# A 31-tap depthwise convolution: three whole channel tiles on TensorE, two time steps per matrix

## The edit

Tiles 5, 6 and 7 now go to TensorE whole, and no tile is shared; VectorE keeps tiles 0, 2 and 4, ScalarE and GpSimd keep 1 and 3. A PE tile is worked in two halves of 64 channels. The gate writes even time steps to 64 partitions of `feed` and odd ones to the other 64, so that one 128x128 matrix (four 64x64 diagonals of taps) does two taps on two time steps at once; a half is 16 float32 matmuls of 128 columns. The taps come in by four small transfers in the first stage, TensorE transposes them into `pair_taps`, GpSimd multiplies the matrices out during the dense layers and writes them to HBM, and they are loaded back through the ring of raw buffers, ahead of the second projection's weights. The first two units of these weights are now split behind the convolution: ScalarE does one after `copy_half(3)` and one after `copy_half(5)`, VectorE does one behind the normalisation and one between its second and third subtraction. ScalarE copies each half with the bias; the transposes put odd time steps first, and the SiLU puts them back in order.

```diff
-OWN_TAPS = [CONF_K] * 4 + [29, 8, 20, 1]
-SHARED = [c for c in range(KD) if OWN_TAPS[c] < CONF_K]
-PE_TAPS = [(c, tap) for c in SHARED for tap in range(OWN_TAPS[c], CONF_K)]
-DIAGS = 8
+DVE_TILES, MADE_TILES, PE_TILES = [0, 2, 4], [1, 3], [5, 6, 7]
+HALVES = 2 * len(PE_TILES)
+SHIFTS = (CONF_K + 1) // 2
+TAP_ROWS = CONF_K + 2
...
-DVE_ORDER = tap_order(0, [0, 18, 33, 44])
-MADE_ORDER = tap_order(1, [0, 15, 29, 30])
+DVE_ORDER = tap_order(DVE_TILES, [0, 18, 33])
+MADE_ORDER = tap_order(MADE_TILES, [0, 15])
...
         def load(sp, k, src, turn=0):
-            if k >= RAW:
+            if isinstance(turn, int) and U_PW2 <= RAW * turn + k < U_PW2 + RAW:
+                sp.wait_ge(half_done, RAW * turn + k - U_PW2 + 1)
+            elif k >= RAW:
                 sp.wait_ge(lo_done, RAW * turn + k - RAW + 1)
...
+                    sp.wait_ge(rows_zeroed, 1)
+                    first = PE_TILES[0] * P
+                    spread = tap_rows.rearrange("r (q s c) -> r q s c", q=HALVES, s=2)
+                    for odd in range(2):
+                        sp.dma_start(spread[1 - odd:CONF_K + 1 - odd, :, odd, :],
+                                     od_w_dw[0][:, first:].rearrange("r (q c) -> r q c", q=HALVES)).then_inc(taps_in, 16)
+                        sp.dma_start(spread[CONF_K + 1:TAP_ROWS, :, odd, :],
+                                     od_b_dw[0:1, first:].rearrange("r (q c) -> r q c", q=HALVES)).then_inc(taps_in, 16)
...
+            for q in range(HALVES):
+                k = U_PW2 + q
+                sp.wait_ge(lo_done, k - RAW + 1)
+                for b in range(2):
+                    sp.wait_ge(mats_out[b], 16 * 2 * (q + 1))
+                sp.dma_start(raw[:, k % RAW, :], mats[q]).then_inc(landed[k % RAW], 16)
...
             pool.wait_ge(xs_ready, 8)
             load_row(od_norm_mix[0:1, :])
+            for n in range(4 * HALVES):
+                q, i = n // 4, n % 4
+                if n >= 2:
+                    pool.wait_ge(mats_out[n % 2], 16 * (n // 2))
+                pool.tensor_tensor(mat_ring[:, n % 2, :].rearrange("p (i c) -> p i c", i=8),
+                                   pair_ident[:, :].unsqueeze(1).to_broadcast([P, 8, P // 2]),
+                                   pair_taps[:, q, 8 * i:8 * (i + 1)].unsqueeze(2).to_broadcast([P, 8, P // 2]),
+                                   ALU.mult).then_inc(mats_made, 1)
+                pool.wait_ge(mats_made, n + 1)
+                pool.dma_start(mats[q][:, 512 * i:512 * (i + 1)], mat_ring[:, n % 2, :]).then_inc(mats_out[n % 2], 16)
...
-            for n, (c, tap) in enumerate(PE_TAPS):
-                if n >= DIAGS:
-                    act.wait_ge(diag_used, n - DIAGS + 1)
-                act.activation(diag[:, n % DIAGS, :], ident, ACT.Copy,
-                               scale=vecT[:, c, V_DW + tap:V_DW + tap + 1]).then_inc(diag_ready, 1)
-                if n >= DIAGS and n % 2:
-                    make_products(1)
+            make_products(4)
+            copy_sum(0)
+            make_products(8)
+            copy_half(0)
+            copy_half(1)
             make_products(len(MADE_ORDER) - made[0])
+            copy_sum(2)
+            copy_half(2)
+            copy_half(3)
+            tick(U_PW2 - 2)
+            copy_half(4)
+            copy_sum(4)
+            copy_half(5)
+            tick(U_PW2 - 1)
...
+            def gate_tile(c):
+                j, m = c // 2, c % 2
+                bank = 4 + 2 * (j % 2)
+                if c in PE_TILES:
+                    for half in range(2):
+                        at = slice(64 * half, 64 * (half + 1))
+                        for odd in range(2):
+                            every = slice(T * m + odd, T * (m + 1), 2)
+                            ins = dve.scalar_tensor_tensor(feed[64 * odd:64 * (odd + 1), 2 * (c - PE_TILES[0]) + half, PAD // 2:],
+                                                           ps[at, bank, every], vecT[at, c, V_BA:V_BA + 1],
+                                                           sg[j % 2][at, every], ALU.add, ALU.mult)
...
             for j in range(N_PW1 // 2):
-                tick(U_PW1 + 2 * j)
+                last = j == N_PW1 // 2 - 1
+                if not last:
+                    tick(U_PW1 + 2 * j)
                 if j:
                     conv_taps(18 * j - 9, 9)
-                tick(U_PW1 + 2 * j + 1)
+                if not last:
+                    tick(U_PW1 + 2 * j + 1)
                 dve.wait_ge(sg_done, 2 * (j + 1))
...
-                conv_taps(18 * j, 9)
-            conv_taps(18 * j + 9)
...
+            conv_taps(18 * j)
...
+            tick(U_PW2 - 2)
             for j in range(4):
+                if j == 2:
+                    tick(U_PW2 - 1)
                 dve.wait_ge(z_hi, j + 1)
...
-            for n, (c, tap) in enumerate(PE_TAPS):
...
-                pe.matmul(shared_sum(c), diag[:, n % DIAGS, :], glu[:, c, tap:tap + T],
-                          start=first, stop=tap == CONF_K - 1).then_inc(diag_used, 1)
+            def half_tile(q):
+                k = U_PW2 + q
+                if q % 2 == 0:
+                    pe.wait_ge(glu_done, PE_TILES[q // 2] + 1)
+                pe.wait_ge(landed[k % RAW], 16 * (k // RAW + 1))
+                for n in range(SHIFTS):
+                    ins = pe.matmul(half_sum(q), raw[:, k % RAW, P * n:P * (n + 1)], feed[:, q, n:n + P],
+                                    start=n == 0, stop=n == SHIFTS - 1)
+                ins.then_inc(half_done, 1)
...
+            for q in range(HALVES):
+                if q == 4:
+                    pe.wait_ge(half_copied, 2)
+                if q == 5:
+                    pe.wait_ge(pool_step, len(POOL_ORDER))
+                    pe.wait_ge(conv_copied, 2)
+                    pe.wait_ge(half_copied, 4)
+                    for t in range(TT):
+                        for c in range(4):
+                            ins = turn_tile(c, t)
+                        ins.then_inc(conv_turned, 1)
+                    for t in range(TT):
+                        for p in range(4):
+                            turn_half(p, t)
+                half_tile(q)
+            pe.wait_ge(conv_copied, 3)
+            for t in range(TT):
+                turn_tile(4, t)
+            pe.wait_ge(half_copied, 5)
+            for t in range(TT):
+                turn_half(4, t)
+            pe.wait_ge(half_copied, 6)
+            for t in range(TT):
+                turn_half(5, t).then_inc(conv_turned, 1)
```

More of the change, by code:

```diff
@@ L32, with tap_order @@
 PAD = CONF_K - 1
-OWN_TAPS = [CONF_K] * 4 + [29, 8, 20, 1]
-SHARED = [c for c in range(KD) if OWN_TAPS[c] < CONF_K]
-PE_TAPS = [(c, tap) for c in SHARED for tap in range(OWN_TAPS[c], CONF_K)]
-DIAGS = 8
-def tap_order(odd, start):
-    tiles = range(odd, KD, 2)
-    steps = [(start[i] + tap, c, tap) for i, c in enumerate(tiles) for tap in range(OWN_TAPS[c])]
+DVE_TILES, MADE_TILES, PE_TILES = [0, 2, 4], [1, 3], [5, 6, 7]
+SLICED = 5
+HALVES = 2 * len(PE_TILES)
+SHIFTS = (CONF_K + 1) // 2
+FEED = (T + PAD) // 2
+TAP_ROWS = CONF_K + 2
+def tap_order(tiles, start):
+    steps = [(start[i] + tap, c, tap) for i, c in enumerate(tiles) for tap in range(CONF_K)]
     return [(c, tap) for _, c, tap in sorted(steps)]
-DVE_ORDER = tap_order(0, [0, 18, 33, 44])
-MADE_ORDER = tap_order(1, [0, 15, 29, 30])
+DVE_ORDER = tap_order(DVE_TILES, [0, 18, 33])
+MADE_ORDER = tap_order(MADE_TILES, [0, 15])
 POOL_ORDER = [(c, tap) for c, tap in MADE_ORDER if tap]
@@ L66 @@
 DENSE = U_PW2 + N_PW2
+assert HALVES == RAW and P * SHIFTS == UNIT
 CHUNKS = FE // 512
@@ L161, in build_program @@
         gnorm_row = sb("gnorm_row", [P, P])
-        diag = sb("diag", [P, DIAGS, P])
+        mat_ring = sb("mat_ring", [P, 2, 512])
+        pair_taps = sb("pair_taps", [P, HALVES, TAP_ROWS])
+        pair_ident = sb("pair_ident", [P, P // 2])
         prod = xs[:, :, :].rearrange("p t (i n) -> p (t i) n", n=T)
@@ L180, in build_program @@
         up_p = [work[:, 1536 + 512 * i:2048 + 512 * i] for i in range(3)]
-        glu = work[:, 0:KD * (T + PAD)].rearrange("p (c t) -> p c t", c=KD)
-        dwc = work[:, 2304:4352].rearrange("p (c t) -> p c t", c=KD)
+        glu = work[:, 0:SLICED * (T + PAD)].rearrange("p (c t) -> p c t", c=SLICED)
+        feed = work[:, SLICED * (T + PAD):KD * (T + PAD)].rearrange("p (q u) -> p q u", q=HALVES)
+        dwc = work[:, 2304:2304 + SLICED * T].rearrange("p (c t) -> p c t", c=SLICED)
+        halves = work[:, 2304 + SLICED * T:4352].rearrange("p (q u) -> p q u", q=HALVES)
+        tap_rows = mat_ring[0:TAP_ROWS, :, :].rearrange("p b n -> p (b n)")[:, 0:P * HALVES]
         sg = [work[:, 4352:4864], work[:, 4864:5376]]
@@ L203, in build_program @@
         tile_done = sem("tile_done")
-        diag_ready = sem("diag_ready")
-        diag_used = sem("diag_used")
+        rows_zeroed = sem("rows_zeroed")
+        taps_in = sem("taps_in")
+        taps_turned = sem("taps_turned")
```

(101 more changed lines are left out.)

## What the kernel has to compute

```python
def causal_depthwise_conv(x, w):
    K, C = w.shape                       # K = CONF_K = 31, C = 1024
    return lax.conv_general_dilated(
        x, w[:, None, :].astype(x.dtype), window_strides=(1,), padding=[(K - 1, 0)],
        dimension_numbers=('NWC', 'WIO', 'NWC'), feature_group_count=C)

def conformer_conv(h, w_pw1, b_pw1, w_dw, b_dw, ln_g, ln_b, w_pw2, b_pw2):
    u = jax.nn.glu(h @ w_pw1 + b_pw1, axis=-1)
    u = causal_depthwise_conv(u, w_dw) + b_dw
    u = jax.nn.silu(layernorm(u, ln_g, ln_b))
    return u @ w_pw2 + b_pw2
```

## Baseline

| | |
|---|---|
| time, median of 3 runs | 1471.94 us (1469.41 to 1473.44) |
| the profiled execution | 1474.48 us, span 1472.7 us |
| granted TensorE clock, mean | 0.992 |
| busy: TensorE matmul, VectorE, ScalarE, GpSimd | 97%, 80%, 65%, 7% |
| chain that ended last | TensorE 90%, ScalarE 3%, VectorE 2%, GpSimd 2% |

### One profiled run, no edit

One profiled execution on the slowest core, in us unless ns is written; L12 is line 12 of the kernel. 1 busy time (PEld: TensorE's weight loads), 2 busy tenths in 40 slices (PEclk: granted clock), 3 DMA queues, 4 the chain that ended last, 5 costly groups with the idle time before them and its releaser, 6 DMA issues.

```text
span 1472.7 us, 18631 instructions
## 1 busy us (share of the span) xinstructions
PE 1435.4 (97%) x7580; PEld 1231.6 (84%) x7581; DVE 1184.8 (80%) x946; ACT 961.4 (65%) x799; POOL 102.0 (7%) x125
## 2 busy tenths in 40 slices
PE   7999999999899899999999999999999999999997
PEld 6998999989777788888888888888888888888885
DVE  4776655546975898899899899889989989988996
ACT  5544443435785677777777777777777767777774
POOL 0320000002960000000000000000000000000000
PEclk9999999999999999999999999999999999999999
DMA  9644565554403599999999999999999999999993
GB/s 289 217 138 158 158 190 182 197 184 148 156 17 128 200 359 361 383 362 374 336 352 357 381 376 351 362 350 362 359 383 364 353 360 362 349 366 386 360 361 140
DMA packets 203017, 425.91 MB, mean 289 GB/s; under 512 B 7682, under 2 KB 52866, under 8 KB 202930
## 3 DMA queue, kind: packets, MB, share of 16 engines
q1 hardware_dynamic: 202066, 421.56, 80.5%
q0 software_dynamic: 864, 3.15, 0.6%
HBM read 423.63 MB, written 1.05 MB: 288 GB/s over the span
## 4 chain that ended last, share of the span: by engine, by line
PE 90%; ACT 3%; DVE 2%; POOL 2%; issue 1%; DMA 1%; SPq 0%; POOLq 0%; DVEq 0%; ACTq 0%
PE ps L1218 28%; PE ps L1220 28%; PE ps L1219 28%; PE ps L1523 2%; POOL work L520 2%; ACT diag L681 1%; DMA raw<-in_ev_w_in 1%; PE ps L1292 1%; PE ps L1276 1%; PE ps L1452 1%; ACT xs L660 1%; PE ps L1453 1%; PE ps L1466 0%; PE ps L1467 0%; DVE w_lo L326 0%
## 5 line engine op out<-in xcount | busy, mean ns | idle before, releaser
L326 DVE TENSOR_TENSOR w_lo<-raw,w_hi 128x2048 fp32r<-128x2048 f32 x399 | 914.4, 2294 | 180.5 <-ACT w_hi L321 178.6
L321 ACT ACTIVATE w_hi<-raw 128x2048 fp32r<-128x2048 f32 x399 | 763.9, 1916 | 250.2 <-PE ps L1220 237.8
L1218 PE MATMUL ps<-w_hi,xT_hi 128*128 128x512 f32 (+1 forms) x960 | 373.6, 389 | 1.4 <-DVE xT_lo L1102 1.4
L1220 PE MATMUL ps<-w_hi,xT_lo 128*128 128x512 f32 (+1 forms) x960 | 367.8, 383 | 0.0
L1219 PE MATMUL ps<-w_lo,xT_hi 128*128 128x512 f32 (+1 forms) x960 | 367.1, 382 | 0.0
L1218 PE MATMUL ps<-w_hi,act_hi 128*128 128x512 f32 x600 | 235.4, 392 | 3.0 <-DVE act_lo L1038 1.8
L1219 PE MATMUL ps<-w_lo,act_hi 128*128 128x512 f32 x600 | 234.2, 390 | 0.0
L1220 PE MATMUL ps<-w_hi,act_lo 128*128 128x512 f32 x600 | 234.2, 390 | 0.0
L1218 PEld LDWEIGHTS ps<-w_hi,xT_hi 128*128 128x128 f32 x960 | 180.5, 188 | 36.9 <-DVE w_lo L326 2.3
L1220 PEld LDWEIGHTS ps<-w_hi,xT_lo 128*128 128x128 f32 x960 | 180.4, 188 | 36.1
L1219 PEld LDWEIGHTS ps<-w_lo,xT_hi 128*128 128x128 f32 x960 | 180.7, 188 | 33.4
(11 more groups left out here) (209 smaller groups left out, 909.2 us busy)
## 6 DMA issues: line engine op xcount, KB each, us to landing
raw<-in_od_moe_w SPq DMA_DIRECT2D x336, 1024.0 KB, 7.1
raw<-in_ev_ffn_w SPq DMA_DIRECT2D x33, 1024.0 KB, 5.3
raw<-in_ev_w_in SPq DMA_DIRECT2D x14, 1024.0 KB, 9.7
raw<-in_od_w_pw SPq DMA_DIRECT2D x12, 1024.0 KB, 5.2
raw<-in_ev_w_out SPq DMA_DIRECT2D x4, 1024.0 KB, 4.8
h<-in_x SPq DMA_DIRECT2D x2, 512.0 KB, 3.9
out<-xs SPq DMA_DIRECT2D x4, 256.0 KB, 2.2
row<-in_ev_norm_mix POOLq DMA_DIRECT2D x1, 512.0 KB, 6.7
```

The source lines that it names most:

```text
L321: act.activation(hi_unit(k), raw[:, k % RAW, :], ACT.Copy).then_inc(hi_done, 1)
L326: dve.tensor_tensor(lo_unit(k), raw[:, k % RAW, :], hi_unit(k).bitcast(F32), ALU.subtract).then_inc(lo_done, 1)
L1218: pe.matmul(into, a_hi, b_hi, start=start, stop=False)
L1220: return pe.matmul(into, a_lo, b_hi, start=False, stop=stop)
```

## A guess before measuring

The prediction took ScalarE, making a diagonal matrix for every TensorE tap, to bound the convolution's last stretch. A gain of 11 us, less about 1 and about 2 us given back, left net 8 us: 1464 us, range 1458 to 1472.

## Timing with the edit

Run time stayed within half a per cent, down by 0.18%.

The changed kernel takes 1471.15 us (median of 12 runs, 1467.89 to 1472.62) against 1472.85 us for the kernel before, timed beside it: a ratio of 0.9982, with a 95% interval of 0.9973 to 0.9990. It is faster by 1.7 us where 8 us had been forecast. The profiled execution took 1472.03 us, with a span of 1470.2 us, 2.5 us shorter than before (these traces are of one execution each).

A forecast was written before the change was run, and what follows sets the result against it.

The forecast's parts named there:

- The convolution module: Convolution's last stretch: removing the diagonals and cutting VectorE's taps from 111 to 93 ends the statistics 11 us sooner.
- the last gate: Gate ahead of the convolution's last taps: expected near 397.5 us, with diagonals and two weight splits removed ahead of it.
- VectorE's taps: After the last gate: VectorE has 39 taps at 0.40 us and ends near 413 us.
- GpSimd's last addition: End of GpSimd's convolution work: at 0.70 us per addition, it ends near 415 us.
- the sixth half tile: TensorE's last half tile: 3.9 us; with transposes and its copy, the last transposes come near 424 us.
- The first five half tiles: TensorE in the convolution: start near 395 us without idle gap, 3.9 us each, five ending near 415 us.
- The tap transfers: First 40 us: four finely cut transfers ahead of the fourth weight unit give back about 2 us.
- The deferred split: Behind the convolution: one weight split sits among the activation's subtractions and gives back about 1 us.
- The way to slower that the forecast named: TensorE's clock at half through the half tiles: six take 47 us, time 1482 us; chance of slower 0.09.
- the 3 us given back: Taken from the 11 us gain: about 1 us for the split among subtractions, about 2 us for first-stage transfers.
- two collisions of the set-up work: Split among the activation's subtractions, about 1 us; four transfers ahead of the fourth weight unit, about 2 us.
- off the path: Dense layers: the matrices made during them were claimed to lie off the path; no cost was counted.

## Review

### Why the forecast was wrong: the size of the first stage's loss

The main cause of the small gain is the four transfers that bring the taps in. They stand on SyncE's queue ahead of the fourth weight load and held it from 19.1 to 28.9 us. By the traces the end of the first stage (the mixer and the dense layer, near 340 us) came 5.1 us late for it, and that was never made up. Put alone into the kernel before, they made it 5.5 us slower (1479.17 against 1473.7 us); cut into rows of 16 and 15 in the changed kernel, they brought the ratio to the kernel before from 0.998 to 0.995.

- **The convolution module: right in size.** The forecast gave it 11 us from the removed diagonals, the smaller share of VectorE and the full half tiles; it gained 10.5. The parts were off and made up for each other. Counted from the module's start, the last gate ended 4 us later than forecast: VectorE had no idle time from 385.2 us on, came to that step's gates 2.5 us after the sigmoid before them had ended (403.7 against 401.2 us), and took 2.9 us for its eight gate instructions. VectorE's taps ended 6 us later than forecast. But neither ends the convolution. The path went through GpSimd's last addition (2 us late, and TensorE waited 3.87 us for it) and the sixth half tile, which took 5.14 us instead of 3.9, at a clock of 0.50 from 424 to 426 us. The first five half tiles took 18.0 us, not 19.5. That the total agrees so well is in part luck.
- **The tap transfers: the step that failed.** They were put at 2 us, a price from no row, because ScalarE already waited 12.4 us for weights in that stage; they cost 5.1 us in the trace of the changed kernel and 5.5 us when put alone into the kernel before. That wait was read as slack, but the transfers stand ahead of the very load that it waits for: the fourth load went out 9.9 us later than before (28.87 against 18.96 us), ScalarE's wait grew from 12.4 to 16.7 us with one split fewer in the stretch, the fourth unit's split started 5.4 us late, TensorE stood 4.73 us for it, and the clock then fell to 0.50 from 42 to 46 us, which the forecast left out for this stage.
- **What a shorter hold was worth.** With rows of 16 and 15 the load was still 6.5 us later than before, but TensorE stood only 1.50 us, its clock stayed at 1.00, and the stage ended 0.6 us sooner than before. So the loss does not go in proportion to the hold. That a hold of 6.5 us is free is not shown either: the kernel before had itself waited 1.86 us there and been granted 0.50 from 26 to 28 us, and the trace with 16 and 15 rows is of the fastest of its five runs.
- **Why 96 KB held the queue: in part their shape.** At 31 rows of 256-byte pieces the DMA engines' share was 0.08, about one engine of 16, and SyncE was held for 9.8 us; at 16 and 15 rows the share was 0.16 in the last 2.5 us before the fourth load, and the hold 6.5 us. The Trainium skill, in "DMA: Bandwidth & Descriptors", section "Why a DMA increments its semaphore by 16 and not by 1", states that a transfer runs on the largest number of engines up to 16 that divides the slowest dimension of both sides, so that 31 rows would run on one; the trace agrees, with 18 GB/s and a share of 0.08 in that stretch. What holds the queue for the 6.5 us that remain stays open.
- **Queue or packets.** With the transfers on GpSimd's queue the fourth load went out at 20.6 us, and the stage still ended 1.5 us late. So by the traces 3.6 of the 5.1 us go when SyncE's queue is rid of them. Of the rest, SyncE's queue was already 1.5 us late at the transfer of the constant masks, behind GpSimd's first tap transfer, and TensorE waited 0.56 us for the taps; that the tap packets' use of the engines made that delay was not tried by itself. The time alone, 1469.49 us (ratio 0.9972), is not clear of the changed kernel's.
- **The deferred split: too small, for a cause left out.** The forecast gave 1 us; it cost 1.8. The split took 4.25 us because GpSimd's 4.7 us of bias additions ran beside it. With these moved to where GpSimd idles, it took 2.28 us and the kernel 1468.72 us (ratio 0.9968, 0.9956 to 0.9980). The Trainium skill, in "SBUF — State Buffer", section "Who interferes with whom", states that a VectorE instruction with two inputs from SBUF contends with a GpSimd instruction that reads SBUF; this pair is such a case, and 4.25 against 2.28 us agrees.
- **The gather before the experts: not in the sum.** It took 1.2 us longer, at a granted clock of 0.50 from 478 to 484 us; before, the clock was 0.59 and 0.56 from 482 to 486 us and 1.00 behind that. The diff has no line of that stage. The trace with rows of 16 and 15 had 1.00 throughout and a gather of 6.1 us. What sets the clock at that place stays open.
- **The way to slower that the forecast named, half tiles at half the clock, happened for a part of one.** TensorE was busy all 5 us from 395 to 400 us, and its clock was 1.00 through the first five half tiles; behind the 3.87 us wait it was 0.50 for the first 2 us of the sixth. The forecast's 1482 us for this way leaves out the 3 us given back that its own sum had; with them it would have been 1485.

The account closes: -10.5 in the module, +5.1, +1.8 and +1.2 given back make -2.4, and the spans differ by 2.5 us. With the tap transfers off SyncE's queue and the bias added early, the kernel took 1464.76 us, a ratio of 0.9943. That this is the forecast's 1464 is chance: the forecast had counted 3 us as given back and put two collisions of the set-up work too low.

### What to carry to other kernels

A wait for loads is not by itself room for more loads: what is put on the queue ahead of the next weights delays them by the time that it holds the queue, and few bytes can hold it long (here 96 KB for 9.8 us). Set-up work "off the path" is judged by where it is issued and which engine it runs beside, not by where its result is used. Before a small transfer goes among large ones, look at its row count; in this kernel two transfers of 16 and 15 rows in place of each one of 31 cut the hold to 6.5 us.

### What the runs showed of the hardware that was not expected

- Four transfers with 96 KB in all held an issuing queue for 9.8 us, and from 24 to 28 us the DMA engines moved 18 GB/s; in the same stretch of the kernel before, with weight loads on the queue, they moved 351.
- Where one wait of TensorE fell from 3.68 to 1.87 us, 1.8 us of waiting came back, and 1.5 us more with a granted clock of 1.00 instead of 0.57. The kernel before had a wait of 1.84 us at the same place and was granted 0.50 from 446 to 448 us, so the length of that one wait does not settle the clock.
